# Feed-forward block, first units: two weight loads issued ahead of stores that stood before them in the queue

**Profile.** One profiled execution on the slowest core, in us unless ns is written; L12 is line 12 of the kernel. 1 busy time (PEld: TensorE's weight loads), 2 busy tenths in 40 slices (PEclk: granted clock), 3 DMA queues, 4 the chain that ended last, 5 costly groups with the idle time before them and its releaser, 6 DMA issues. The chain is left out here.

```text
span 2724.0 us, 43163 instructions
## 1 busy us (share of the span) xinstructions
PE 2595.8 (95%) x16709; PEld 2502.8 (92%) x16709; DVE 1454.5 (53%) x2543; ACT 918.4 (34%) x1720; POOL 59.7 (2%) x59
## 2 busy tenths in 40 slices
PE   8998997999999999999999899988999999999998
PEld 7998987999999999999999777768899999999998
DVE  5323664665555544448313666673665555544446
ACT  4101334434433211114223454553444433211113
POOL 0000000000000000000000000000000000000000
PEclk9999998999999999999999999999999999999999
DMA  3325542123333322221243212120123333322221
GB/s 123 98 94 141 146 135 63 47 64 100 99 110 111 123 95 94 94 86 40 93 133 99 64 48 71 55 88 24 39 69 97 99 108 99 141 95 94 94 78 65
DMA packets 290048, 246.01 MB, mean 90 GB/s; under 512 B 18504, under 2 KB 270880, under 8 KB 289936
## 3 DMA queue, kind: packets, MB, share of 16 engines
q1 hardware_dynamic: 236504, 191.10, 22.8%
q10 hardware_dynamic: 53432, 53.38, 6.0%
HBM read 175.65 MB, written 68.72 MB: 90 GB/s over the span
## 5 line engine op out<-in xcount | busy, mean ns | idle before, releaser
L519 PE MATMUL PS<-XH,WH 128*128 128x352 f32 x2928 | 962.9, 329 | 20.5 <-DVE WL L1711 9.7
L521 PE MATMUL PS<-XH,WL 128*128 128x352 f32 x2928 | 945.2, 323 | 0.0
L520 PE MATMUL PS<-XL,WH 128*128 128x352 f32 x2928 | 944.4, 323 | 0.0
L519 PEld LDWEIGHTS PS<-XH,WH 128*128 128x128 f32 x2928 | 554.2, 189 | 26.2 <-DVE WL L1711 11.4
L520 PEld LDWEIGHTS PS<-XL,WH 128*128 128x128 f32 x2928 | 555.4, 190 | 0.0
L521 PEld LDWEIGHTS PS<-XH,WL 128*128 128x128 f32 x2928 | 553.8, 189 | 0.0
L1142 ACT ACTIVATE WH<-WR 128x1024 fp32r<-128x1024 f32 x180 | 191.1, 1062 | 839.0 <-PE PS L521 623.8
L1711 DVE TENSOR_TENSOR WL<-WR,WH 128x1024 fp32r<-128x1024 f32 x180 | 220.2, 1224 | 248.1 <-ACT WH L1142 248.1
L2233 DVE TENSOR_TENSOR Y<-Y,PS 128x352 f32<-128x352 f32 x288 | 149.7, 520 | 266.0 <-PE PS L521 266.0
L519 PE MATMUL PS<-HH,WH 128*128 128x352 f32 x872 | 283.4, 325 | 1.2 <-DVE HL L2189 0.8
L521 PE MATMUL PS<-HH,WL 128*128 128x352 f32 x872 | 282.4, 324 | 0.0
(11 more groups left out here) (280 smaller groups left out, 3324.5 us busy)
## 6 DMA issues: line engine op xcount, KB each, us to landing
h_s<-HO SPq DMA_DIRECT2D x192, 176.0 KB, 1.9
WR<-in_w_up SPq DMA_DIRECT2D x64, 512.0 KB, 4.7
WR<-in_w_down SPq DMA_DIRECT2D x64, 512.0 KB, 3.5
STG<-h_s SPq DMA_DIRECT2D x32, 528.0 KB, 4.3
proj_s<-STG ACTq DMA_DIRECT2D x24, 528.0 KB, 2.7
WR<-in_w_in_a SPq DMA_DIRECT2D x24, 512.0 KB, 3.8
SQ<-h_s SPq DMA_DIRECT2D x16, 528.0 KB, 4.5
WR<-in_w_kv SPq DMA_DIRECT2D x16, 512.0 KB, 4.1
```

The lines of the kernel that those rows point to most:

```text
L519: pe.matmul(out, lh, rh, start=start, stop=False, skip_group_check=skip)
L520: pe.matmul(out, lh, rl, start=False, stop=False, skip_group_check=skip)
L521: return pe.matmul(out, ll, rh, start=False, stop=stop, skip_group_check=skip)
```

**Starting point.**

| what | value |
|---|---|
| time, median of 3 runs | 2727.28 us (2725.47 to 2728.38) |
| profiled execution: own time, span | 2726.02 us, 2724.0 us |
| TensorE matmul busy (PE) | 2595.8 us, 95% |
| VectorE (DVE), ScalarE (ACT) busy | 1454.5 us (53%), 918.4 us (34%) |
| chain that ended last | L519, L520 and L521, the matmuls: 8% each |
| DMA | 246.01 MB, mean 90 GB/s |

**Computes.**

```python
def sqrelu_mlp(x, w_up, w_down):
    return jnp.square(jax.nn.relu(x @ w_up)) @ w_down      # w_up 1024x4096, w_down 4096x1024, f32
...
        x = x + rmsnorm(h, p['g_mix_post'][l])
        f = sqrelu_mlp(rmsnorm(x, p['g_ffn_pre'][l]), p['w_up'][l], p['w_down'][l])
        x = x + rmsnorm(f, p['g_ffn_post'][l])
```

**Change tried.**

`stored(u)` is three stores, one for each group of a unit's columns, each after its square. The load of the seventh unit (`u0 + 6`) is now issued before the fourth unit's three stores, and that of the eighth unit (`u0 + 7`) after the second of them, ahead of its third and of the fifth unit's stores. The order of the stores among themselves is kept; nothing else changes. Both layers run this code.

```diff
                 for t in range(9):
                     store(t, 96 * l + t + 1, t % 3, t // 3)
                     if t == 5:
                         load(u0 + 5, 1, weight_cols(up, 5))
-                stored(3)
                 load(u0 + 6, 0, weight_cols(up, 6))
+                for t in range(2):
+                    store(9 + t, 96 * l + 10 + t, 3, t)
+                load(u0 + 7, 1, weight_cols(up, 7))
+                store(11, 96 * l + 12, 3, 2)
                 stored(4)
-                load(u0 + 7, 1, weight_cols(up, 7))
                 stored(5)
```

**After the run.** The edit saved 0.59% of the run time.

The kernel takes 2709.95 us after the change (median of 4 runs, 2708.37 to 2712.47) against 2727.83 us in 4 runs of the kernel before: a ratio of 0.9941, 95% interval 0.9929 to 0.9953, or 12.8 to 19.4 us less. The spans of the two profiled executions are 2710.5 and 2724.0 us.

What follows compares the result with a forecast made beforehand. TensorE was taken to bound the kernel; 11.0 us of pause plus 2 x 1.95 us of lowered clock gave 14.9 us less, nearly all reaching the end: 2712.6 us, range 2709 to 2719 us.

Steps and rivals of the forecast that it cites:

- The main cause: Each layer's TensorE pause for ScalarE's copy L1434, behind weight sums awaiting the eighth unit's load: 11.0 us for two, all goes.
- The sum: Both layers: 11.0 us of TensorE pause plus 2 x 1.95 us of lowered clock behind it, 14.9 us less.
- The new place of the bound: Weight sums: VectorE's own earlier work, done near 605, then holds them; they move forward by about 6.5 us.
- The way to no gain that was named: VectorE's and ScalarE's fixed order keeps the copy late, or next pair pauses: near 2727 us; chance within 0.2% 0.06.
- The third store of the fourth unit: In the load and store queue: comes at most a load's issue later, 0.43 us, and nothing waits for it.

**Why the prediction was right.**

**The main cause, shown.** The eighth unit's load stood in the SyncE queue behind stores that waited for the fifth unit's squares. VectorE needs that unit's weights for the four weight sums, and by the fixed orders of VectorE and ScalarE a copy that TensorE waits for (ScalarE's, of the first product of the first pair of units) comes only after those sums. So TensorE stood still for 5.73 us in layer 0 and 5.29 us in layer 1, and then ran at half its clock (granted clock 0.50) for some 4 us each time. Moving the load alone, with the seventh unit's load put back behind the fourth unit's stores, gave the whole gain within the intervals (2709.71 us, 15.1 us less than the kernel before on the same chip); moving the seventh unit's load alone gave 3.2 us of it (2721.64 us, against 2724.79 us for that kernel before). That the pause hangs on the sums is seen too: in all five kernels that have a pause (the kernel before and four with the two loads in other places), TensorE resumed 8.54 to 8.56 us after the sums began, in both layers, wherever the load had put them.

**Time lost follows the place of that one load.** For each kernel, the two pauses, the clock's cost (matmuls short of 62 in the 10 us behind a pause, which is the count at a clock of 1.00, times the 0.16 us at which they follow one another there), and both added to the changed kernel's 2709.95 us. Where the table doesn't say otherwise, the seventh unit's load stands ahead of the fourth unit's stores:

| eighth unit's load stands behind | pauses, us | clock, us | 2709.95 + both | measured, us |
|---|---|---|---|---|
| fourth unit's second store (the change) | 0 | 0 | | 2709.95 |
| fourth unit's third store, seventh unit's load just ahead of it | 0.58 + 0.54 | 0 | 2711.1 | 2709.71 |
| fifth unit's first store | 1.64 + 0.89 | 0 | 2712.5 | 2711.99 |
| fifth unit's second store | 3.20 + 3.22 | 9 + 9 matmuls: 2.9 | 2719.3 | 2719.58 |
| fifth unit's third store, seventh unit's load early | 4.50 + 4.47 | 15 + 10: 4.0 | 2722.9 | 2721.64 |
| fifth unit's third store, seventh unit's late (before) | 5.73 + 5.29 | 11 + 13: 3.8 | 2724.8 | 2724.79 |

No line is off by more than 1.4 us. The changed kernel's own time is from another set of runs than the rest, one in which the kernel before took 3.0 us longer, so part of that closeness is luck; the differences among the lower five lines are from one set.

**The sum.** It was forecast as 11.0 us of pause and 2 x 1.95 us of clock, 14.9 us, or 7.45 us a layer, and 2712.6 us as the time. The pauses are gone from the trace of the changed kernel, and the clock is 1.00 where it was 0.79 and 0.76 in 10 us; by the matmuls missing there (11 and 13) the clock had cost 3.8 us, against 3.9 us forecast. From the fifth unit's split to the last `w_up` loads the layers took 7.93 and 7.83 us less, 15.8 us in all, so the sum was 0.9 us short. The spans of the two profiled executions fell by 13.5 us, though the changed kernel's was 1.27 us late before the edit could act: 14.8 us from there to the end. Outside of the two layers' stretches it lost 1.0 us that the edit doesn't touch, so that 14.8 us comes so near to 14.9 us is luck. The medians fell by 17.9 us (12.8 to 19.4). 14.9 us lies within that; the other 3 us can't be told from the spread of the kernel before, whose median was 2727.83 us in one set of runs and 2724.79 us in another.

**The new place of the bound.** The forecast said that VectorE's own earlier work would then hold the sums, some 6.5 us earlier than before. Measured from the split of the fifth unit they start 6.54 us earlier (19.07 instead of 25.61 us), and VectorE does not idle before them; in layer 1 they start 6.10 us earlier (19.07 instead of 25.17 us). The copy was put at 613.4 us, in time for TensorE at 614.2 us; taking off the 1.27 us by which that execution was late, it ended at 613.34, and TensorE came to it at 613.96. So 0.6 us of slack is left, in layer 1 too (2041.43 and 2042.05 us), and this tells why the seventh unit's load is worth little beyond this: with it back behind the fourth unit's stores the sums come 1.2 us later, and about 0.6 us of pause appears.

**The way to no gain that was named**, the copy staying late from the engines' fixed order or a new pause in the next pair, did not occur: windows of 10 us behind the old pause hold 65 matmuls with TensorE busy throughout, and from 615 to 870 us and from 2042 to 2290 us, the rest of each layer's `w_up` units, TensorE's list of waits is empty. VectorE idles 4.22 us for a load before the next pair's sums (layer 0), but TensorE does not wait for what follows from it. The third store of the fourth unit, which now stands behind a load, is waited for by nothing in the list of waits from 575 to 630 us.

The Trainium skill, in "DMA: Bandwidth & Descriptors", section "Anatomy of one DMA — SWDGE (gpsimd) path", says that any semaphore wait happens on the issuing sequencer before dispatch and that DMA engines themselves don't wait; the section is on DMAs from GpSimd, while the queue here is SyncE's. These traces agree as far as the issue goes: with the load put back one store further each time, behind the fifth unit's first, second and third store, it went out at 599.30, 602.39 and 603.04 us, each time 0.4 us after the end of the square that the store waited for (598.91, 602.01 and 602.65 us). The Trainium skill, in the table at the head of "TensorE: Matmul & The Clock Gate", calls the queues of ScalarE and VectorE strictly first in, first out. The traces agree: in the kernel before, TensorE had ended its products and stood still from 614.3 us, yet the copy of the first of them started only at 619.45 us, behind the eighth unit's split in ScalarE's order, which began at 618.50 us and took 1.04 us.

**What to carry to other kernels.**

When one queue carries loads and stores, a store's wait for its data is a wait for every load behind it: look in the timeline of the queue for loads that go out right after a store which had to wait, and ask what the first use of that load holds up. Put such a load behind the last thing that it really needs, and check how much slack is left in front of the next bound; here moving one load behind one store fewer was worth 2 to 8 us, and the last 0.6 us of pause cost nothing that could be timed. A pause of TensorE is priced with the granted clock of the windows behind it, not with its length alone.

**What the runs showed of the hardware.**

The cost of the clock was not a share of the pause. Behind pauses of 0.54, 0.58, 0.89 and 1.64 us the granted clock stayed at 1.00 (2.4 GHz); behind each of those of 3.20 to 5.73 us it fell, down to 0.50 (1.2 GHz) in the 4 us behind the pauses of the kernel before, and the matmuls lost (9, 9, 15, 10, 11, 13 short of the 62 that 10 us hold at a clock of 1.00, in the order of the pauses 3.20, 3.22, 4.50, 4.47, 5.73, 5.29 us) did not grow in line with the pause. That is why the kernels with the load behind the fifth unit's first and second store lie 7.6 us apart, with only 3.9 us between their pauses: the 18 matmuls lost in the second one are worth 2.9 us more. In two cases the fall came after TensorE had begun again: behind the 3.22 us pause of layer 1 the first 0.8 us ran at 1.00, and the 3.8 us after it at 0.58; behind the 4.47 us pause of layer 1 it was 0.91 and then 0.57.
